# Wide U products, reordered loads and stage edges, and no filler products in a two-layer decoder trunk

### What does this kernel compute?

```python
for i in range(DEPTH):                       # 2 layers
    a = rmsnorm(h, attn_norm_w[i])
    fq, fk, fv, ff, nq, nkc, nvc, nks, nvs, nkw, nvw, ng, dq, dk, dv = split_proj(a @ w_in[i])
    ...
    mix = jnp.concatenate([o_fox.reshape(b, s, -1), o_nsa.reshape(b, s, -1), o_diff.reshape(b, s, -1)], axis=-1)
    h = h + mix @ w_out[i]
    h = h + peer_ffn(rmsnorm(h, ffn_norm_w[i]), peer_w_q[i], peer_sub_keys[i], peer_u[i], peer_v[i])
    gate = jax.nn.sigmoid((rmsnorm(h, ple_norm_w[i]) @ ple_w_gate[i]).astype(jnp.float32)).astype(h.dtype)
    h = h + gate * (p[i] @ ple_w_proj[i])

def peer_ffn(x, w_q, sub_keys, u, v):        # 8 heads, top 16 of 128 x 128 experts
    ...
    hid = jax.nn.gelu(jnp.einsum('btd,bthkd->bthk', xb, u[eb]).astype(jnp.float32), approximate=False)
    w = (gb * hid).astype(x.dtype)
    return jnp.einsum('bthk,bthkd->btd', w, v[eb])
```

### What was edited?

The high and low parts of the activations lie side by side (`xx`), so that one 512-column product gives high x high and high x low, in two PSUM banks' halves, and a 256-column one adds low x high. This holds for pairs 17 to 63 of each layer. The two halves are added behind it, and GELU and gating work in PSUM. `hidden` now comes behind `weighted` and goes one pair further ahead. Some low parts of the first quarter, the loads of the start, the remainder slot and the layer boundary are ordered anew, and all calls of `keep_clock` are gone.

```diff
-        xh = sb("xh", [P, DC, SEQ], F32R)
-        xl = sb("xl", [P, DC, SEQ], F32R)
+        xx = sb("xx", [P, DC, 2, SEQ], F32R)
+        xh, xl = xx[:, :, 0, :], xx[:, :, 1, :]
...
+        def summed(j):
+
+            return psum[:, 4:6, j * SEQ:(j + 1) * SEQ]
+
...
-            sp.dma_start(h[:, :, :], x.rearrange("o (t p) d -> p (o t) d", p=P)).then_inc(ld_x, 16)
...
+            sp.dma_start(ring[:, 0, :], stream[0]).then_inc(slot_ld[0], 16)
+            sp.dma_start(kst[:, 0:K_TRI], consts[:, 0:K_TRI]).then_inc(ld_id, 16)
+            for c in range(2):
+                sp.dma_start(h[:, :, c * 512:(c + 1) * 512], x_rows[:, :, c * 512:(c + 1) * 512]).then_inc(ld_x[c], 16)
+            sp.dma_start(sm[:, :, 0:M_POS], col_rows[:, :, 0:M_POS]).then_inc(ld_norm, 16)
+            sp.dma_start(ring[:, 1, :], stream[1]).then_inc(slot_ld[1], 16)
+            sp.dma_start(kst[:, K_TRI:CONST], consts[:, K_TRI:CONST]).then_inc(ld_const, 16)
...
-                    keep_clock(12, 4)
...
-                keep_clock(4, 4)
                 pe.wait_ge(fox_ok, L + 1)
                 mix_turn(0)
-                keep_clock(4, 4)
                 pe.wait_ge(mix_ok, L + 1)
                 mix_turn(3)
...
-                keep_clock(14, 0)
                 for b in range(4):
                     pe.wait_ge(xn_ok, 4 * L + b + 1)
                     turn(b, xn, b)
-                keep_clock(4, 4)
...
+                def hidden_wide(i, p):
+
+                    w = [a.rearrange("p (e k n) -> p e k n", e=2, k=DC) for a in parts(L, u_slot(p))]
+                    if isinstance(i, int) and (2 * i + p) % QP == 1:
+                        pe.wait_ge(gelu_ok, L * PAIRS + 2 * i + p)
+                    else:
+                        pe.wait_ge(w_ok, L * PAIRS + 2 * i + p)
+                    for e in range(2):
+                        half(L, u_slot(p), e, i)
+                        for k in range(DC):
+                            pe.matmul(bank(4 + e, 512), w[0][:, e, k, :], xx[:, k, :, :].rearrange("p a t -> p (a t)"),
+                                      start=(k == 0), stop=False, skip_group_check=True)
+                            ins = pe.matmul(bank(4 + e, SEQ), w[1][:, e, k, :], xh[:, k, :], start=False, stop=(k == DC - 1),
+                                            skip_group_check=True)
+                    ins.then_inc(slot_used, 1)
...
+                hidden_wide(0, LEAD)
+                def rounds(quarter, i):
+
+                    for k in range(2):
+                        p = quarter * QP + k
+                        weighted(i, p)
+                        if quarter < QUARTERS - 1:
+                            spread_wide(q0 + (quarter + 1) * NB + 2 * i + k, k)
+                        hidden_wide(i, p + 2)
+
...
+                def gelu_wide(i, p):
+
+                    used(act, L, u_slot(p) + 4 * i)
+                    g = GL[:, p % 2, :].rearrange("p (e t) -> p e t", e=2)
+                    act.activation(g, summed(1), ACT.Copy).then_inc(hc_ok, 1)
+                    if not isinstance(i, int) or p < PAIRS - 1:
+                        high_half(L, u_slot(p + 1), i, 0)
+                    act.wait_ge(hs_ok, L * (PAIRS - QP - 1) + 2 * i + p - QP)
+                    to = g if isinstance(i, int) and (2 * i + p) % QP == 0 else summed(0)
+                    act.activation(to, summed(0), ACT.Gelu).then_inc(gelu_ok, 1)
+                    if not isinstance(i, int) or p < PAIRS - 1:
+                        high_half(L, u_slot(p + 1), i, 1)
...
+                def weigh_wide(i, p):
+
+                    n = L * PAIRS + 2 * i + p
...
+                    dve.wait_ge(gelu_ok, n + 1)
+                    dve.tensor_tensor(summed(0), summed(0), g, ALU.mult).then_inc(w1_ok, 1)
+                    dve.wait_ge(w1_ok, n + 1)
...
+                    dve.tensor_copy(hi_, summed(0)).then_inc(w2_ok, 1)
+                    dve.wait_ge(w2_ok, n + 1)
+                    dve.tensor_tensor(lo_, summed(0), hi_.bitcast(F32), ALU.subtract).then_inc(w_ok, 1)
...
+                def halves_added(i, p):
+
+                    n = L * (PAIRS - QP - 1) + 2 * i + p - QP
+                    dve.wait_ge(hc_ok, n)
+                    dve.tensor_tensor(summed(0), summed(0), GL[:, p % 2, :].rearrange("p (e t) -> p e t", e=2),
+                                      ALU.add).then_inc(hs_ok, 1)
...
                             low(i, quarter * QP + k)
                             ahead(quarter, i, k)
-                            weigh(i, quarter * QP + k + 1)
+                            halves_added(i, quarter * QP + k + 1)
+                            weigh_wide(i, quarter * QP + k + 1)
                             pieces_added(quarter + 1, i, k)
```

More of the change, by code:

```diff
@@ L89 @@
 EARLY = 8
-assert NB == QP
+AFTER = {1: EARLY + 3, 4: EARLY + 4, 7: EARLY + 5, 10: EARLY + 6, 13: EARLY + 7}
+assert NB == QP and max(AFTER.values()) == QP - 1
 M_NORM = 0
@@ L311, in trunk @@
         gden = ar(A_RT + 3840, 2, T, PH)
-        ld_x, ld_rows, ld_cols, ld_const, ld_pos = (sem(n) for n in ("ld_x", "ld_rows", "ld_cols", "ld_const", "ld_pos"))
+        ld_rows, ld_cols, ld_const, ld_pos = (sem(n) for n in ("ld_rows", "ld_cols", "ld_const", "ld_pos"))
+        ld_x, ld_id, ld_norm = [sem(f"ld_x{c}") for c in range(2)], sem("ld_id"), sem("ld_norm")
         hi_ok, lo_ok, ulo_ok, vlo_ok, xh_ok = (sem(n) for n in ("hi_ok", "lo_ok", "ulo_ok", "vlo_ok", "xh_ok"))
@@ L413, in _ @@
         def _(sp):
-            sp.dma_start(h[:, :, :], x.rearrange("o (t p) d -> p (o t) d", p=P)).then_inc(ld_x, 16)
[L415 to L422, removed]
+            x_rows, col_rows = x.rearrange("o (t p) d -> p (o t) d", p=P), cols.rearrange("l p n -> p l n")
+            sp.dma_start(ring[:, 0, :], stream[0]).then_inc(slot_ld[0], 16)
[5 more added lines that the diff above has]
+            sp.dma_start(kst[:, K_TRI:CONST], consts[:, K_TRI:CONST]).then_inc(ld_const, 16)
+            sp.dma_start(posi[:, :], positions.rearrange("o (t p) -> p (o t)", p=P),
+                         allow_slow_non_contiguous=True).then_inc(ld_pos, 16)
+            sp.dma_start(sm[:, :, M_POS:COLS], col_rows[:, :, M_POS:COLS]).then_inc(ld_cols, 16)
+            sp.dma_start(ring[:, 2, :], stream[2]).then_inc(slot_ld[2], 16)
+            sp.dma_start(smr[:, :], rows[0]).then_inc(ld_rows, 16)
+            sp.dma_start(ring[:, 3, :], stream[3]).then_inc(slot_ld[3], 16)
             with sp.Fori(1, LAYERS * SLOTS // RING) as i:
@@ L491, in token_major, with first_chunk @@
                 return ins
-            def first_chunk(b, L, s, n, middle=None, order=range(4)):
+            def first_chunk(b, L, s, n, middle=None, order=range(4), passes=((0, 1, 2), (3,))):
                 wv = [a[:, 0:DC * CHUNK].rearrange("p (k n) -> p k n", k=DC) for a in parts(L, s)]
                 halves = [2 * order[m] // (DC // 2) for m in range(4)]
[L497 to L506, removed]
-                        middle()
[L508 to L512, removed]
@@ new lines, in first_chunk @@
+                for ms in passes:
+                    for t in range(T):
+                        for m in ms:
+                            if t == 0:
+                                pe.wait_ge(xt_ok, 4 * n + m + 1)
+                                if halves[m] not in halves[:m]:
+                                    half(L, s, halves[m])
+                            for k in (2 * order[m], 2 * order[m] + 1):
+                                ins = product(bank(b, CHUNK, at=t * CHUNK), [a[:, k, t * P:(t + 1) * P] for a in (xh, xl)],
+                                              [a[:, k, :] for a in wv], t == 0 and k == 2 * order[0], k == 2 * order[3] + 1,
+                                              skip_group_check=True)
+                    if ms == passes[0] and middle is not None:
+                        middle()
@@ new lines, in first_chunk, with last_gate_chunk @@
+                return ins
+            def last_gate_chunk(b, L, s):
+                wv = [a[:, 0:DC * CHUNK].rearrange("p (k n) -> p k n", k=DC) for a in parts(L, s)]
+                for m in range(4):
+                    if m % 2 == 0:
+                        half(L, s, m // 2)
+                    for t in range(T):
+                        for k in (2 * m, 2 * m + 1):
+                            ins = product(bank(b, CHUNK, at=t * CHUNK), [a[:, k, t * P:(t + 1) * P] for a in (xh, xl)],
+                                          [a[:, k, :] for a in wv], t == 0 and k == 0, k == DC - 1, skip_group_check=True)
+                    if m < 3:
+                        ins.then_inc(x_free, 1)
@@ L558, in chunk @@
                     if i == I_KCV:
-                        ins = first_chunk(chunk_bank(i), L, IN_SLOT[i], 4 * L, last_turn if L else None)
+                        ins = first_chunk(chunk_bank(i), L, IN_SLOT[i], 4 * L, last_turn if L else None,
+                                          passes=((0, 1), (2,), (3,)))
                     elif i != I_REM:
```

(90 more changed lines are left out.)

52 lines of the change are left out of this document (22 added, 30 removed).

### What did one profiled run look like?

One profiled execution on the slowest core, in us unless ns is written; L12 is line 12 of the kernel. 1 busy time (PEld: TensorE's weight loads), 2 busy tenths in 40 slices (PEclk: granted clock), 3 DMA queues, 4 the chain that ended last, 5 costly groups with the idle time before them and its releaser, 6 DMA issues.

```text
span 2134.3 us, 44490 instructions
## 1 busy us (share of the span) xinstructions
PE 2063.9 (97%) x16926; PEld 1884.4 (88%) x16926; DVE 1632.9 (77%) x2755; ACT 954.9 (45%) x1423; POOL 854.2 (40%) x360
## 2 busy tenths in 40 slices
PE   6999989999999999999989999799999999999998
PEld 6989989888998999999889899797889898989997
DVE  4472898998998999666354738989899989977773
ACT  5574433334444444343555644343344444444344
POOL 4535730004344444444555277100044444344444
PEclk9999999999999999999999999899999999999999
DMA  6415432444455544555444044334455444555552
GB/s 242 141 39 179 155 135 109 160 165 172 177 183 174 183 177 183 177 185 189 159 161 156 21 158 160 117 130 168 157 177 177 177 178 177 177 178 189 184 192 104
DMA packets 48521, 342.59 MB, mean 161 GB/s; under 512 B 5536, under 2 KB 6560, under 8 KB 7200
## 3 DMA queue, kind: packets, MB, share of 16 engines
q1 hardware_dynamic: 47984, 337.94, 44.2%
q10 hardware_dynamic: 432, 3.21, 0.4%
HBM read 340.08 MB, written 1.05 MB: 160 GB/s over the span
## 4 chain that ended last, share of the span: by engine, by line
PE 87%; DVE 5%; ACT 3%; issue 2%; POOL 1%; DMA 1%; SPq 0%; DVEq 0%; ACTq 0%; POOLq 0%
PE psum L455 26%; PE psum L456 25%; PE psum L457 25%; PE psum L778 2%; PE psum L787 1%; POOL wl L375 1%; ACT wh L363 1%; DVE wl L375 1%; DMA ring<-stream 1%; PE psum L681 1%; PE psum L615 1%; PE psum L748 1%; PE psum L549 1%; PE psum L547 1%; DVE arena L1672 1%
## 5 line engine op out<-in xcount | busy, mean ns | idle before, releaser
L375 POOL TENSOR_TENSOR wl<-ring,wh 128x1024 fp32r<-128x1024 f32 x336 | 829.5, 2490 | 1238.4 <-ACT wh L363 1235.1
L363 ACT ACTIVATE wh<-ring 128x1024 fp32r<-128x1024 f32 x628 | 627.9, 1047 | 377.6 <-PE psum L457 365.0
L455 PE MATMUL psum<-xh,wh 128*128 128x256 f32 (+1 forms) x2320 | 669.1, 288 | 13.1 <-DVE wl L375 12.2
L456 PE MATMUL psum<-xl,wh 128*128 128x256 f32 (+1 forms) x2320 | 660.4, 285 | 0.0
L457 PE MATMUL psum<-xh,wl 128*128 128x256 f32 (+1 forms) x2320 | 660.3, 285 | 0.0
L455 PEld LDWEIGHTS psum<-xh,wh 128*128 128x128 f32 (+1 forms) x2320 | 447.9, 193 | 15.4 <-issue 13.8
L456 PEld LDWEIGHTS psum<-xl,wh 128*128 128x128 f32 (+1 forms) x2320 | 448.3, 193 | 1.3
L457 PEld LDWEIGHTS psum<-xh,wl 128*128 128x128 f32 (+1 forms) x2320 | 447.6, 193 | 0.2
L455 PE MATMUL psum<-wh,Wh 128*128 128x512 f32 (+1 forms) x1056 | 412.9, 391 | 4.2 <-POOL Wl L1236 2.0
L456 PE MATMUL psum<-wl,Wh 128*128 128x512 f32 (+1 forms) x1056 | 408.7, 387 | 0.0
L457 PE MATMUL psum<-wh,Wl 128*128 128x512 f32 (+1 forms) x1056 | 407.6, 386 | 0.0
(11 more groups left out here) (236 smaller groups left out, 2031.7 us busy)
## 6 DMA issues: line engine op xcount, KB each, us to landing
ring<-stream SPq DMA_DIRECT2D x318, 1024.0 KB, 4.8
arena<-keys ACTq DMA_DIRECT2D x2, 1024.0 KB, 6.8
smr<-rows SPq DMA_DIRECT2D x1, 1090.0 KB, 10.9
smr<-rows ACTq DMA_DIRECT2D x1, 1090.0 KB, 5.3
h<-x SPq DMA_DIRECT2D x1, 1024.0 KB, 5.0
out<-h SPq DMA_DIRECT2D x4, 256.0 KB, 2.1
sm<-cols SPq DMA_DIRECT2D x1, 728.0 KB, 9.0
kst<-consts SPq DMA_DIRECT2D x1, 495.5 KB, 7.7
```

The costliest lines, as they stand in the source:

```text
L363: nc.scalar.activation(wh[:, buffer_of(L, n), c], ring[:, (L * SLOTS + n) % RING, c], ACT.Copy).then_inc(hi_ok, 1)
L375: eng.tensor_tensor(wl[:, b, c], ring[:, (L * SLOTS + n) % RING, c], wh[:, b, c].bitcast(F32), ALU.subtract).then_inc(done, 1)
L455: pe.matmul(o, a[0], b[0], start=start, stop=False, **kw)
L456: pe.matmul(o, a[0], b[1], start=False, stop=False, **kw)
```

### How long did it take before?

| | us |
|---|---|
| time, median of 3 runs (2129.5 to 2130.44) | 2129.86 |
| the profiled execution's own time | 2136.08 |
| its span | 2134.3 |
| TensorE busy (97% of the span) | 2063.9 |
| VectorE busy (77%) | 1632.9 |
| ScalarE busy (45%) | 954.9 |
| GpSimd busy (40%) | 854.2 |

### What was predicted before the run?

The prediction took TensorE, never resting in the expert stage, as the limit. Its terms summed as -17-8-3-5-4+12 = -25 us, giving 2105 us, range 2078 to 2133.

### What happened to the run time?

New time over old: 0.9843, so faster.

| | before | after |
|---|---|---|
| time, median, us | 2129.86 | 2096.43 (4 runs, 2094.78 to 2098.58) |
| ratio, 95% interval | | 0.9843 (0.9826 to 0.9860) |
| profiled execution, us | 2136.08 | 2097.74 |
| its span, us | 2134.3 | 2095.9 |

A forecast was written before the change was run, and what follows sets the result against it.

The forecast's parts named there:

- The chain behind a U product: Expert stage: copy, sum, GELU and three VectorE passes take about 5 us, barely fitting behind the 5.5 us V product.
- The way in which it could have ended slower: Expert stage: Wh and Wl passes keep 2 to 3 us, chain overruns 3 us in 94 pairs, near 2390 us; slower 0.17.
- The routing edge: Outside the expert stage, TensorE waits 12.2 us for V or U halves; earlier halves give back about 8 us.
- The earlier loads: Outside the expert stage, TensorE waits 11.3 us for the constants; earlier loads give back about 3 us.
- The remainder and the layer boundary: The remainder and the layer boundary, ordered anew, should give some 5 us.
- the clock term: Without the 64 keepers (products on constants): 4 us won, about 12 us lost to products at lower clock after pauses.
- the gains at the edges: Outside wide U products: about 8 us from earlier halves, 3 from earlier loads, some 5 from remainder and layer boundary.
- the width term: Expert stage: one 512-column U product saves 0.011 us per block over two of 256, 1504 blocks, about 17 us.

### Why was the prediction right, and which terms were off?

The main cause of the 33.4 us, and the largest single one, is the width of the U product. TensorE is the limit in the expert stage and never waits there; the new form starts 32 products per pair where the old one started 48, and each start, with its weight load, costs about 0.01 us beyond its columns. With the wide product alone issued again as two narrow ones, the two wide stages (pairs 17 to 63 of each layer) grew from 532.0 and 531.9 us to 539.7 us each, against 540.1 us in the kernel before, and the time from 0.9843 to 0.9917 of the kernel before. So the width gives 15.5 us, nearly half of the gain. The prediction had 17 us for this term, 0.011 us for each of 1504 blocks, from the distance between starts in the old trace (0.228 us for 512 columns, 0.1195 us for 256). The mechanism holds, and so does the sum. That the size came out so near is in part luck: the rows were of the fourth quarter, and there a pair gained 0.11 us (from 11.22 to 11.11 us) where 16 x 0.011 is 0.18; the two other wide quarters gained 0.20 us (from 11.78 to 11.58), and the mean lies between.

It predicted 2105 us in a range of 2078 to 2133, and the time was 2096.4: the sign and the range were right, the gain 33 us where 25 were forecast. Term by term:

- The chain behind a U product (copy, sum, GELU, three VectorE passes) was put at about 5 us, just inside the V product's 5.5 us. It takes 4.63 us from the first V product's start to the end of Wl (907.10 to 911.73 us), so 0.83 us are left in the fourth quarter. TensorE's records show no stop there.
- The way in which it could have ended slower, the passes that write Wh and Wl keeping their 2 to 3 us, was a real danger, and the choice of PSUM for the sums is what avoided it. With the gated sums sent through SBUF again the subtraction took 2.75 us, TensorE waited 128.2 us for it and the kernel took 2264.33 us. The forecast of 2390 us for that case was too far: a pair grew by 1.6 us in quarters 2 and 3 (11.58 to 13.18) and by 2 us and more in the fourth (11.11 to 13.07 and up to 14.72), not by 3 throughout, because the cast is held for the rest of one GpSimd subtraction only and took 1.3 us.
- The routing edge was put at 8 us. The stretch saved 7.7 us, and putting the old order of the early U products and low parts back cost 5.9 us of it, with the two waits of 6.1 us back and the granted clock at 0.97 instead of 0.99. Right in mechanism and size.
- The earlier loads were put at 3 us. TensorE's first transposition began at 8.2 us instead of 11.3: right.
- The remainder and the layer boundary were put at 5 us; this was too small. The stretch from the last V product to the second layer's feature rows fell from 53.8 to 47.0 us, the end of the second layer by 1.9 us, and with the old gate order put back the first of these was 56.4 us. The attention projections saved 2.5 us. Together that is 11.2 us.
- The step that failed is the clock term: without the products on constants 12 us were to be lost at the lower clock after TensorE's pauses and 4 won, 8 net. No row stood behind the 12 us; of the 4 us won, 1.9 and 2.4 us showed at the start. Taking the products out of the old kernel cost 1.7 us by the medians, with a ratio of 1.0008 (0.9999 to 1.0018). Putting them back into the changed one saved 6.0 us by the ratios, whose intervals overlap; 3.4 us of it are two pauses of TensorE where none of these products stands near, and against a kernel without the products and without the pauses the traces leave 5.2 us. So they are worth some 2 to 5 us here, not eight. In the kernel before, the clock was lowest around the routing (0.97 and 0.96 over those stretches), behind TensorE's waits of 6.1 us, and no such product stood there. The change removed those waits, and the mean clock rose from 0.988 to 0.993 without any of them. The stretch of mixing, output product and norm, where most of them stood, did become 2.7 us longer over both layers (201.4 to 204.1), with the clock from the mixing on at 0.94 where it had been 1.00 and 0.97. With the products back it took 203.9 us, and in four other builds without them 205.7 to 207.4 us.

So the two larger errors went the same way: a net loss of 8 us was foreseen that was 2 to 5, and the gains at the edges were 6 us larger than foreseen. Both made the forecast too slow; only the width term, 1.5 us smaller than foreseen, took some of it back.

What stays open: why a block of the wide product costs less in quarters 2 and 3 (a U product of 5.63 us that includes a slow first start behind the gate product) than in the fourth (5.64 us with no such start); and the two pauses of 1.5 and 1.6 us that TensorE has in the second layer's compression products in some kernels and not in others. Neither was isolated. In the changed kernel's trace a 16 KB transfer of an instruction queue (q8) lands at 1087.51 and at 1092.93 us, and TensorE goes on 1.4 to 1.5 us behind each; in the three other traces with pauses the first one ends 1.3 us behind such a landing. So loading of program code is the likely cause, but the kernel with the products put back has such a transfer in the same place (1084.19 us) and no pause, so what makes it come too late isn't shown. The start's loads and the remainder's order were not put back by themselves; they are read from the traces alone.

### What carries over to other kernels?

Where TensorE is the limit and never waits, count starts as well as columns: a stationary tile that is multiplied with two 256-column operands is worth one 512-column product if the operands can lie side by side, here 0.1 to 0.2 us of 11.2 to 11.8 us per pair. Before adding or removing products that keep the clock up, look at where the granted clock falls and which wait stands before it; here removing the two waits of 6.1 us was worth 5.9 us, and the 64 fillers some 2 to 5 us. And a short VectorE pass that takes four times its usual time beside a busy GpSimd may only need one of its operands in PSUM.

### What did the runs show of the hardware?

VectorE's cast and its subtraction of two SBUF tensors were held while a GpSimd subtraction over SBUF ran: in the kernel before, at 128x512 elements, they took 0.43 and 0.69 us in the first quarter, where GpSimd is idle (0.35 us busy from 320 to 480 us), and 2.42 and 2.77 us beside it. The timelines show which end they wait for. In the kernel before, GpSimd has two subtractions, to 718.74 and to 721.28 us, and of VectorE's two passes the cast ends behind the first (719.03 us) and the subtraction behind the second (721.83 us):

```profile
716.14 5.14 POOL L375 TENSOR_TENSOR wl<-ring,wh 128x1024 fp32r<-128x1024 f32 x2 [6.12 <-ACT wh L363]
716.60 2.43 DVE L1700 CAST Wh<-arena 128x512 fp32r<-128x512 f32 x1
719.06 2.77 DVE L1702 TENSOR_TENSOR Wl<-arena,Wh 128x512 fp32r<-128x512 f32 x1
```

In the changed kernel the same two passes run while GpSimd is at work from 714.43 to 719.17 us, and end long before it does:

```profile
714.43 4.74 POOL L377 TENSOR_TENSOR wl<-ring,wh 128x1024 fp32r<-128x1024 f32 x2 [6.83 <-ACT wh L365]
715.80 0.69 DVE L1748 CAST Wh<-psum 128x512 fp32r<-128x512 f32 x1
716.53 0.69 DVE L1750 TENSOR_TENSOR Wl<-psum,Wh 128x512 fp32r<-128x512 f32 x1
```

Not every VectorE pass in SBUF is held: in the kernel before, 89 passes of FIND_INDEX8 over one SBUF tensor of 128x128 elements lay wholly inside a GpSimd subtraction and took at most 0.29 us, as 39 outside one did.

The Trainium skill, "SBUF — State Buffer", section "Who interferes with whom", says that VectorE and GpSimd share one pair of SBUF ports as an exclusive lock, and that a VectorE instruction with at most one SBUF input, outside the modes that use two ports, doesn't contend. These traces agree: 0.69 us with one operand from PSUM, 2.75 to 2.77 us with two from SBUF.

The cast alone, without GpSimd beside it, is slower from PSUM (0.69 us) than from SBUF (0.43 us). The Trainium skill, "VectorE: DVE Perf Modes", section "Why PSUM operands drop a tier", says that a PSUM operand holds a 4-byte pass to its plain rate; the two numbers agree with that. So the change paid 0.26 us per cast, against its time alone in SBUF, to be rid of 2 us of waiting.

The distance between starts has a part that doesn't depend on the columns: with the granted clock at 1.00, starts were 0.1195 us apart at 256 columns and 0.228 us at 512, so the second 256 columns add 0.1085 us, and 0.011 us of each distance is left beside the columns. In these rows each start has a weight load of its own, so this part can be the product's or the load's. With the wide product issued as two narrow ones, 1504 more starts took 15.5 us, 0.0103 us each.
